# A two-layer hybrid trunk on one core: a shorter state recurrence, a token shift moved into attention, a dense product on split operands, and norm sums in four groups

### Which function is being tuned?

```python
def centred_token_shift(p, mu_prev, mu_next):        # over the tokens of each stream
    return p + mu_prev * (prev - p) + mu_next * (nxt - p)

def rwkv_scan(...):                                  # 4 heads of 64, both directions
    def step(S, inp):
        sa = jnp.einsum('bhvk,bhk->bhv', S, -kkt)
        S = S * wt[:, :, None, :] + sa[..., None] * (kkt * at)[:, :, None, :] + vt[..., None] * kt[:, :, None, :]
        return S, jnp.einsum('bhvk,bhk->bhv', S, rt)

def swiglu(h, w1, w3, w2):                           # w2 is 2816 x 1024 in the dense layer
    return (jax.nn.silu(h @ w1) * (h @ w3)) @ w2

def mixing_sublayer(x, l, shift, scale, gate, P, cache):
    h = rms_norm(x, nw[0]) * (1 + scale) + shift
    ...
    x = x + gate * rms_norm(concat([o_hg, o_mla, o_rw]) @ P['w_out'][l], nw[1])

def channel_sublayer(x, l, shift, scale, gate, P):
    h = rms_norm(x, nw[2]) * (1 + scale) + shift
    ...
    x = x + gate * rms_norm(f, nw[3])
```

### Which lines change?

Five things are rewritten; the expert layer is as it was.

1. RWKV's recurrence. A matrix M = I + (product of two known matrices) is formed for every chunk, along with a known addend, so that a step of the state is one product and one eviction. The prompt's and the sample's first steps go together: seven steps in place of ten. The intermediate vector `sa`, computed before for each step, becomes part of matrices known ahead.

```diff
-                                last = mm(ps[64 * e:64 * e + 64, 4 + 2 * (s % 2) + p, 0:64], ktok[r_, c, hc],
...
-                    known(0, 1).then_inc(S("rw_kn"), 1)
-                    pe.wait_ge(S("rw_kn"), at("rw_kn", l, d + 1))
-                    for s in range(10):
-                        q = order[s]
-                        c, cc = divmod(q, 2)
-                        r_ = slice(64 * cc, 64 * cc + 64)
-                        pe.wait_ge(S("rw_h"), at("rw_h", l, 10 * d + s + 1))
-                        for h in range(HEADS):
-                            p, e = divmod(h, 2)
-                            last = mm(ps[r_, 2 * e + p, 0:64], gt[64 * e:64 * e + 64, c, p, r_],
-                                      hin[64 * e:64 * e + 64, q, p], start=False, stop=True)
-                        last.then_inc(S("rw_sa"), 1)
-                        if s < 9:
-                            known(s + 1, 0)
-                        pe.wait_ge(S("rw_saf"), at("rw_saf", l, 10 * d + s + 1))
-                        for h in range(HEADS):
-                            p, e = divmod(h, 2)
-                            last = mm(ps[64 * e:64 * e + 64, 4 + 2 * (s % 2) + p, 0:64],
-                                      btok[r_, c, 64 * h:64 * h + 64], sa[r_, c, 64 * h:64 * h + 64],
-                                      start=False, stop=True)
-                        last.then_inc(S("rw_hu"), 1)
-                        if s < 9:
-                            known(s + 1, 1)
+                    for s_ in range(3):
+                        if s_ == 1:
+                            pe.wait_ge(S("rw_gtd"), at("rw_gtd", l, d + 1))
+                        else:
+                            pe.wait_ge(S("rw_gtf"), at("rw_gtf", l, 2 * d + 1 + s_ // 2))
+                        for c in RW_SETS[s_]:
+                            for p, e, cc in quarters:
+                                hc = slice(64 * (2 * p + e), 64 * (2 * p + e) + 64)
+                                out = rw_pair(RW_MT_BANK, c, cc)[rows[e], 64 * p:64 * p + 64]
+                                mm(out, ident[rows[cc], rows[cc]], ident[rows[cc], rows[cc]], start=True, stop=False)
+                                last = mm(out, gtok[rows[cc], c, hc], btok[rows[cc], c, hc], start=False, stop=True)
+                    last.then_inc(S("rw_mt"), 1)
+                    for c in range(NT):
+                        for p, e, cc in quarters:
+                            hc = slice(64 * (2 * p + e), 64 * (2 * p + e) + 64)
+                            out = rw_pair(RW_CC_BANK, c, cc)[rows[e], 64 * p:64 * p + 64]
+                            mm(out, btok[rows[cc], c, hc], sa[rows[cc], c, hc], start=True, stop=False)
+                            last = mm(out, ktok[rows[cc], c, hc], vtok[rows[cc], c, hc], start=False, stop=True)
+                    last.then_inc(S("rw_cc"), 1)
...
+                    def step(q, bank):
+                        for p in range(2):
+                            for e in range(2):
+                                last = mm(ps[rows[e], bank, 64 * p:64 * p + 64], mt[rows[e], q, p], hin[rows[e], q, p],
+                                          start=True, stop=True)
+                        last.then_inc(S("rw_hu"), 1)
...
+                    for i in range(RW_STEPS):
+                        pe.wait_ge(S("rw_h"), at("rw_h", l, 8 * d + i + 1))
+                        step(2 + i if d == 0 else 9 - i, 5)
+                        if i == 0:
+                            step(1 - d, 6)
+                        if i < NT:
...
+                    for cc in range(2):
+                        for a, b in ((0, 4), (4, 5)):
+                            n = b - a
+                            src = ps[:, RW_CC_BANK[cc if n == 4 else 2 + cc], 0:P * n].rearrange("p (c s v) -> p c s v", s=2, v=64)
+                            tt(cw[:, 2 * a + cc:2 * b:2], src, w_q[:, 2 * a + cc:2 * b:2].to_broadcast([P, n, 2, 64]), ALU.mult)
+                    ve.drain()
+                    cp(hin[:, 1 - d], cw[:, d])
+                    done("rw_h", l)
...
+                    def step(k, q, bank, dst):
+                        ve.wait_ge(S("rw_hu"), at("rw_hu", l, 8 * d + k + 1))
+                        for p in range(2):
+                            last = stt(dst[:, p], ps[:, bank, 64 * p:64 * p + 64], wend[:, p * 10 + q:p * 10 + q + 1], cw[:, q, p],
+                                       ALU.mult, ALU.add)
+                        return last
...
+                    for i in range(RW_STEPS):
+                        q = 2 + i if d == 0 else 9 - i
+                        if 0 < i <= NT:
+                            within(i - 1)
+                        elif i:
+                            ve.wait_ge(S("rw_q"), at("rw_q", l, d + 1))
+                            queries(0, 0, 4)
+                        step(i + (i > 0), q, 5, hin[:, q + 1 - 2 * d]).then_inc(S("rw_h"), 1)
+                        if i == 0:
+                            step(1, 1 - d, 6, rfin)
+                    queries(1, 0, 4)
+                    queries(0, 4, 5)
```

```diff
+                def tokens(k):
+                    i, part_ = divmod(k, 3)
+                    if i < 9 and part_ == 0:
+                        ts(slot(RW_R + i), slot(PJ_RW + i), slot(53)[:, i:i + 1], None, ALU.mult)
+                    elif i < 9:
+                        mu, da, db, sa_, sb_ = ((V_MUP, 1, 0, 0, 1), (V_MUN, 0, 1, 1, 0))[part_ - 1]
+                        for a, b in GROUPS:
+                            dst = slot(RW_R + i)[:, a + da:b - db]
+                            stt(dst, slot(PJ_RW + i)[:, a + sa_:b - sb_], V(l, mu + i), dst, ALU.mult, ALU.add)
+                    elif k == 27:
+                        for p in range(2):
+                            ts(slot(RW_KK + p), slot(RW_K + p), V(l, V_KK + p), None, ALU.mult)
+                    elif k == 28:
+                        tt(slot(RW_SQ, 2), slot(RW_KK, 2), slot(RW_KK, 2), ALU.mult)
+                    elif k == 29:
+                        for p in range(2):
+                            stt(slot(RW_RK[p]), slot(RW_R + p), V(l, V_RK + p), slot(RW_K + p), ALU.mult, ALU.mult)
...
+                        tokens(n - MH)
                     if n:
```

```diff
-                head_sums(8, "rw_ss", 2, l)
+                def inner(t, wcol, r_, b):
+                    for p in range(2):
+                        for hf in range(2):
+                            last = mm(ps[:, b + 2 * p + hf, 0:HALF], sw[r_, wcol + p * P:wcol + (p + 1) * P],
+                                      slot(t)[r_, hf * HALF:(hf + 1) * HALF], start=True, stop=True)
+                    return last
+                pe.wait_ge(S("rw_sh"), at("rw_sh", l, 1))
+                head_squares(RW_SQ, "rw_ss", l)
                 pe.wait_ge(S("rw_th"), at("rw_th", l, 1))
-                for p in range(2):
-                    for hf in range(2):
-                        last = mm(ps[:, 2 * p + hf, 0:HALF], sw[:, W_G2 + p * P:W_G2 + (p + 1) * P],
-                                  slot(48)[:, hf * HALF:(hf + 1) * HALF], start=True, stop=True)
-                last.then_inc(S("rw_g"), 1)
+                inner(RW_W, W_W2, rows[0], 0).then_inc(S("rw_wa"), 1)
+                head_spread(2, l)
+                pe.wait_ge(S("rw_sg"), at("rw_sg", l, 1))
+                inner(RW_A, W_A2, rows[0], 0).then_inc(S("rw_wa"), 1)
+                pe.wait_ge(S("rw_kn_ok"), at("rw_kn_ok", l, 1))
+                transposes(RW_V, 4, S("rw_vt"))
+                pe.wait_ge(S("rw_sg"), at("rw_sg", l, 2))
+                inner(RW_G, W_G2, slice(0, P), 0).then_inc(S("rw_g"), 1)
+                pe.wait_ge(S("rw_vf"), at("rw_vf", l, 1))
+                block_sums(RW_RK, 4, S("rw_bs"))
                 pe.wait_ge(S("rw_gf"), at("rw_gf", l, 1))
...
-                pe.wait_ge(S("rw_b"), at("rw_b", l, 1))
-                block_sums(10, 4, S("rw_bs"))
-                pe.wait_ge(S("rw_vf"), at("rw_vf", l, 1))
                 pe.wait_ge(S("rw_bf"), at("rw_bf", l, 1))
                 for d in range(2):
                     if d:
-                        pe.wait_ge(S("rw_yf"), at("rw_yf", l, NT))
-                    for t, wcol, b in ((46, W_W2, 0), (47, W_A2, 4)):
-                        for p in range(2):
-                            for hf in range(2):
-                                last = mm(ps[:, b + 2 * p + hf, 0:HALF], sw[rows[d], wcol + p * P:wcol + (p + 1) * P],
-                                          slot(t)[rows[d], hf * HALF:(hf + 1) * HALF], start=True, stop=True)
-                        last.then_inc(S("rw_wa"), 1)
+                        pe.wait_ge(S("rw_yf"), at("rw_yf", l, 1))
+                        inner(RW_W, W_W2, rows[d], 0).then_inc(S("rw_wa"), 1)
+                        inner(RW_A, W_A2, rows[d], 4).then_inc(S("rw_wa"), 1)
                     pe.wait_ge(S("rw_t"), at("rw_t", l, d + 1))
...
+                    if d == 0:
+                        ve.wait_ge(S("rw_ss"), at("rw_ss", l, 1))
```

(156 more changed lines are left out.)

442 lines of the change are left out of this document (230 added, 212 removed).

### What does the profiler show before the change?

One profiled execution on the slowest core, in us unless ns is written; L12 is line 12 of the kernel. 1 busy time (PEld: TensorE's weight loads), 2 busy tenths in 40 slices (PEclk: granted clock), 3 DMA queues, 4 the chain that ended last, 5 costly groups with the idle time before them and its releaser, 6 DMA issues.

```text
span 3156.4 us, 53084 instructions
## 1 busy us (share of the span) xinstructions
PE 2593.5 (82%) x23471; PEld 2248.0 (71%) x23471; DVE 1596.1 (51%) x2012; ACT 1106.4 (35%) x1347; POOL 42.0 (1%) x44
## 2 busy tenths in 40 slices
PE   7879859938678799999879769757776499999994
PEld 5669846838667799977669756646675378888883
DVE  6642264465643322200141455555544388888885
ACT  6641223521212311100031214421113367777773
POOL 0000000000000000000000000000000100000001
PEclk9889968968879899999989868977878699999996
DMA  8932100000001321211112100000000589999994
GB/s 324 354 118 81 67 3 2 1 1 3 3 34 61 147 80 66 80 67 54 54 35 73 54 3 2 1 1 2 3 3 1 218 350 395 398 395 398 395 387 173
DMA packets 63108, 385.56 MB, mean 122 GB/s; under 512 B 6640, under 2 KB 12720, under 8 KB 21808
## 3 DMA queue, kind: packets, MB, share of 16 engines
q1 hardware_dynamic: 53296, 343.95, 28.5%
q0 software_dynamic: 5328, 19.40, 1.6%
q10 hardware_dynamic: 4272, 19.06, 1.5%
HBM read 356.01 MB, written 26.38 MB: 121 GB/s over the span
## 4 chain that ended last, share of the span: by engine, by line
PE 75%; DVE 13%; ACT 5%; DVEq 2%; DMA 2%; issue 2%; POOL 0%; ACTq 0%; SPq 0%; POOLq 0%
PE ps L517 16%; PE ps L1096 12%; PE ps L521 8%; PE ps L1023 6%; PE ps L1100 6%; PE ps L751 3%; PE ps L762 2%; PE ps L864 2%; PE ps L862 1%; DMA ring<-stream_d 1%; PE ps L580 1%; ACT hi_r L1164 1%; PE ps L570 1%; PE ps L850 1%; DVE raw_r L1581 1%
## 5 line engine op out<-in xcount | busy, mean ns | idle before, releaser
L517 PE MATMUL ps<-work_r,work_r 128*128 128x320 f32 x3328 | 519.1, 314 | 84.7 <-DVE work_r L1607 84.7
L517 PEld LDWEIGHTS ps<-work_r,work_r 128*128 128x128 f32 x3328 | 500.4, 191 | 86.6 <-ACT work_r L1164 44.2
L1164 ACT ACTIVATE work<-ps 128x256 f32<-128x256 f32 (+9 forms) x479 | 199.9, 454 | 862.2 <-PE ps L875 182.7
L1096 PE MATMUL ps<-hi_r,sw_r 128*128 128x512 f32 x1632 | 398.2, 397 | 17.5 <-ACT hi_r L1164 10.7
L1096 PEld LDWEIGHTS ps<-hi_r,sw_r 128*128 128x128 f32 x1632 | 309.7, 191 | 82.4 <-issue 18.3
L1164 ACT ACTIVATE hi_r<-ring 128x2048 fp32r<-128x2048 f32 x152 | 284.5, 1906 | 81.2 <-PE ps L1100 60.6
L521 PE MATMUL ps<-work_r,work_r 128*128 128x320 f32 x1664 | 260.9, 309 | 0.0
L2099 DVE TENSOR_TENSOR raw_r<-ring,hi_r 128x2048 fp32r<-128x2048 f32 x104 | 233.6, 2288 | 38.4 <-ACT hi_r L1164 38.4
L521 PEld LDWEIGHTS ps<-work_r,work_r 128*128 128x128 f32 x1664 | 248.3, 188 | 0.0
L2099 DVE TENSOR_TENSOR raw_r<-work,hi_r 128x2048 fp32r<-128x2048 f32 x100 | 224.7, 2288 | 35.8 <-ACT hi_r L1164 35.8
L1164 ACT ACTIVATE work_r<-ring 128x1024 fp32r<-128x1024 f32 x108 | 113.5, 1055 | 296.6 <-PE ps L521 272.6
(11 more groups left out here) (323 smaller groups left out, 3612.8 us busy)
## 6 DMA issues: line engine op xcount, KB each, us to landing
ring<-stream_d SPq DMA_DIRECT2D x217, 1024.0 KB, 6.2
work<-stream_d SPq DMA_DIRECT2D x100, 1024.0 KB, 8.1
moe_x<-work POOLq DMA_DIRECT2D x17, 512.0 KB, 5.6
work<-moe_x SPq DMA_DIRECT2D x17, 512.0 KB, 10.0
moe_y<-work ACTq DMA_DIRECT2D x17, 512.0 KB, 7.9
sw<-sw_d ACTq DMA_DIRECT2D x2, 2336.0 KB, 10.1
x<-x_in ACTq DMA_DIRECT2D x1, 2560.0 KB, 10.6
y<-x SPq DMA_DIRECT2D x5, 512.0 KB, 3.5
```

Of the source, the lines that this page charges most:

```text
L517: mm(out, stat(hi, k), mov(x_, k, i), start=(k == 0 and x_ == 0), stop=False)
L1096: mm(ps[:, bank, :], a[:, k * P:(k + 1) * P], moving(w_, k), start=(k == 0 and a is hi), stop=False)
L1164: return act(dst, src, ACT.Copy)
```

### How long did it take before?

| what | value |
|---|---|
| median of 3 runs | 3154.36 us (3151.22 to 3154.8) |
| the profiled execution's own time | 3157.99 us |
| its span | 3156.4 us |
| TensorE busy | 2593.5 us (82%) |
| VectorE busy | 1596.1 us (51%) |
| ScalarE busy | 1106.4 us (35%) |
| GpSimd busy | 42.0 us (1%) |
| share of the chain that ended last | PE 75%, DVE 13%, ACT 5% |
| mean granted TensorE clock | 0.878 |

### What happened to the run time?

Run time went down by 5.1%.

| | before | after |
|---|---|---|
| median, us | 3154.58 (4 runs, 3151.22 to 3161.6) | 2994.96 (4 runs, 2992.21 to 2996.89) |
| ratio | | 0.9491, 95% interval 0.9473 to 0.9508 |
| span of the profiled execution, us | 3156.4 | 2990.6 |
| PE busy, us | 2593.5 | 2526.2 |
| VectorE busy, us | 1596.1 | 1609.2 |

The kernel became 160 us faster, where 179 were forecast. The end of attention is the end of its last output product; both directions are done where the head sums behind them start.

A forecast was written before the change was run, and what follows sets the result against it. One chain of dependent work was taken to set the time: TensorE in the dense product, alternating engines in RWKV and norms. Terms summed to about 187 us less, some taken off for unforeseen waits: 2975 us, range 2930 to 3035.

The forecast's parts named there:

- The recurrence: RWKV's state recurrence, from the last eviction before it to the next direction's first product: 12 us less, four times, 48.
- the 8 us charged on attention: Attention, bound by TensorE, takes in the token shift's pieces in VectorE's gaps: a charge of 4 us per layer.
- RWKV's start: From the token shift to the first decay product, 43 us before: 33 us less per layer, 66 in two.
- Dense product 2: Eleven weight pairs as rounded matmuls, 14.1 us against 17.33 each: 36 us less, 28 after sums and splits under it.
- the shorter tail behind it: Last norm behind the second dense product: a shorter tail, about 8 us less.
- The forming of the matrices and addends: Recurrence, each direction: forming M and the addends costs about 10 us.
- The seven steps: Recurrence, each direction: seven steps of about 1.4 us, another 10 us.
- The outputs: Recurrence, each direction: the outputs cost 5 us.
- The norms: Norms, with shorter reciprocal, copies off the path, weights split ahead and first sums hidden: 45 us less in all.
- The shorter factor: Norms: reciprocal from 4.15 to about 1.1 us; with neighbours and spreading product 3 us for each of the other six.
- GpSimd's copies: Eight ScalarE copies of 0.63 us leave the path of four norms that feed products: about 5 us each.
- The feared slower outcome: 32 GpSimd copies and 60 attention pieces hold their chains 4 us each: about 3330 us; slower given 0.03.

### Why was the prediction right, and where its terms were off?

The kernel became faster because work left the one dependent chain: 159.6 us by the medians, from 3154.58 to 2994.96, ratio 0.9491 (0.9473 to 0.9508). The largest cause that a run isolates is RWKV's token shift, moved under attention: with its 30 pieces put back behind attention alone the kernel took 3047.5 us, 52.5 more. Next is the second dense product on split operands: put back to plain float32 alone, the kernel took 3033.5 us, 38.5 more. The two make 91 of the 160 us. By the two traces, whose spans differ by 165.8 us, RWKV's two starts gave 70.4 us, the norms some 51.6 (10.6 of them open, see 6), the second dense product 27.1 and the recurrence 16.7.

The terms of the forecast added up to about 187 us, and 2975 us took off a little: 20 us too low. The recurrence alone gave 31 us less than its term; the 8 us charged on attention, which were hardly needed, and 4 us more at RWKV's starts made up for part of it.

1. RWKV's start was forecast at 33 us less a layer; it was 35.1 and 35.3, and the mechanism was right. With the shift put back behind attention the start took 28.3 and 26.9 us more, measured with 27 drains of VectorE between the pieces and so some 4 us high; the shift took 23.9 us there before the change. The new order of the products is the rest, 7 to 11 us a layer. The charge of 4 us a layer on attention was too much: attention is bound by TensorE, a step is 2.74 us with or without a piece, and all thirty cost 0.7 us a layer.

2. Dense product 2 was forecast at 36 us less, from 17.33 against 14.1 us a weight pair, with 8 us of it given back to the norm sums and splits put under it, so 28; and 8 us were expected from the shorter tail behind it. All of this held. A pair takes 14.3 us; from the first product to the end of the last are 164.9 us with six norm sums inside, against 192.0 of before without them, 27.1 less. From there to the norm's factor are 4.6 us (1475.91 to 1480.46) against 14.7 (1555.31 to 1569.96), 10.1 less, of which 3 are the shorter reciprocal. A norm sum in four groups takes 0.41 us inside that stage, against 1.09 us in the old form. For plain float32 the Trainium skill, "FP8 and Floating Point Precision", section "TensorE Precision Notes", states four passes through the array; here a product of 320 columns takes 17.33 / 32 = 0.54 us plain and 4.69 / 32 = 0.147 rounded, a ratio of 3.7, which agrees. So three rounded products, 0.44 us, cost less than one plain.

3. The recurrence was the mis-sized term: 48 us were forecast, 12 a direction, and the four directions gave 1.1, 3.0, 3.5 and 9.1 us, 16.7 in all, part of it under a higher granted TensorE clock (0.83 and 0.86 over the two layers' stretches, 0.78 before). In the first direction of layer 0, before the change, the steps took 26.5 us (752.36 to 778.89) and the outputs 11.1 (778.89 to 790.04).

The forming of the matrices and addends was set at 10 us and took 14.5 (709.48 to 723.97). The 80 products at its head were widened from 64 to 128 columns and take 4.58 us; their narrower form had taken 1.40 us, only 0.76 of it ahead of 752.36, where the forecast began to count. It names no term for the widening. What stands behind them took 9.9 us.

The seven steps were forecast at 1.4 us each, 10 in all. Up to the query products they took 10.6 (723.97 to 734.53), but not as forecast, and the total is partly luck: that stretch holds six steps, the seventh stands under the query products, and from the second on a step took 1.95 us. The step waited for its neighbours: 1.18 us of TensorE's scores within a chunk and 0.70 us of VectorE's mask took turns on one pair of PSUM banks, and the state's product waited in line behind them. The scores were slow too because the granted clock was 0.53 there; where it rose to 1.00, in the fourth direction, they took 0.74 us and a step 1.51. With two pairs of banks by turns a step took 1.27 us at the lower clock and 1.07 at the higher, the stretch fell from 10.6 to 7.2 us, and the kernel took 2985.2 us.

The outputs were set at 5 us and took 10.7 (734.53 to 745.20), about as long as before. So the state's own chain had been more than halved, but the forming stands ahead of it in line: 14.5 + 10.6 us against 26.5 for the steps of before. The outputs gave 0.4 us, and the triangular systems ahead took 55.2 us (654.27 to 709.48) against 54.3 (698.06 to 752.36).

4. The norms were forecast at 45 us and the 8 of the tail, 53, and gave 51.6 by the traces: 10.6 at the first norm, 6.3 from the output projection to product 2, 21.1 behind product 2 (48.2 less its own 27.1) and 13.6 ahead of the router. That the sum is so near is luck: the copies gave far less than the 20 us set for them and cost a wait besides, and the rest gave more. The shorter factor is right (4.15 us of reciprocal became 1.15). Behind product 2, from the second factor to layer 1's first high x low matmuls, are 16.0 us against 23.0; 2.3 of these 7.0 us are the copies', and the rest, which the weights split ahead should explain, no run took back alone. The step that failed is GpSimd's copies, said to take 5 us off each of four norms. With the copies back on ScalarE two of these norms grew by 2.3 and 1.8 us only. VectorE's products and remainders pace them almost as ScalarE did: 14.0 us for both (971.86 to 985.87) against 8 x 1.72 = 13.8 for ScalarE with the copies. And the copies have a cost that was not looked for: GpSimd runs in order, so in layer 0 its zero fill of the expert buffer starts behind them, and ScalarE, by a wait that the change put ahead of the first hidden tile's split, waits 16.9 us for that fill before the next weight split. TensorE stands idle for 12.2 us. With that wait moved by two tiles the kernel took 2984.2 us, with the copies on ScalarE 2984.9. So the copies on GpSimd together with that wait lose about 10 us by the medians, and without the wait they are worth next to nothing. The intervals of the ratios overlap the changed kernel's; what settles it is the stretch from output projection to product 2: 402.6 and 404.3 us in the two runs, against 417.1 changed and 417.1 to 419.4 in three other runs.

5. The feared slower outcome, copies and pieces that hold their chains by several us a step, did not come: the 30 pieces cost 0.7 us a layer.

6. Of the 10.6 us before the first projection little can be claimed. That stretch is the same program in the changed kernel and four of its variants, and it took 198.0 to 215.9 us in their profiles. How much the hidden first sums brought stays open.

### What carries over to other kernels?

A serial step that is made shorter by half is only worth what the work interleaved with it allows: before counting steps, put the longest loop through one buffer beside them, and add what must be formed ahead of them: here 14.5 us of forming stood before 10.6 us of steps. Elementwise work is free inside a stage that another engine bounds, as long as the engine still waits in each period; read that wait from the timeline (here 0.56 us in 2.74). And an engine that looks idle may have a task later in its order on which somebody else waits: follow what stands behind the slot that new work is given.

### What did the runs show of the hardware?

GpSimd's cast of a 128x640 tile took 0.72 us while VectorE multiplied an SBUF tile by one in PSUM, and 3.55 / 3 = 1.18 us while VectorE subtracted two SBUF tiles. VectorE's subtractions suffered too: four in a row beside the casts took 5.02 us (978.56 to 983.58), 1.26 each (the last ran partly beside a memset of GpSimd), against three in 2.29 us, 0.76 each, with GpSimd silent. In the timeline of the changed kernel:

```profile
973.98 0.72 POOL L514 CAST work_r<-work 128x640 fp32r<-128x640 f32 x1 [487.77 <-ACT work L1351]
...
978.56 1.33 DVE L1765 TENSOR_TENSOR work_r<-work,work_r 128x640 fp32r<-128x640 f32 x1
...
983.58 1.55 DVE L1765 TENSOR_TENSOR work_r<-work,work_r 128x640 fp32r<-128x640 f32 x2
```

and of the kernel with the copies on ScalarE:

```profile
971.57 2.29 DVE L1772 TENSOR_TENSOR work_r<-work,work_r 128x640 fp32r<-128x640 f32 x3
```

The Trainium skill, "Trainium Architecture — The Big Picture", section "What this means for kernel authors", names one port pair shared by VectorE and GpSimd as the only contention on the engines' side of SBUF, and calls it an exclusive lock. Both engines' longer times agree with a shared port, though these runs do not tell an exclusive lock from another form of sharing.

A norm sum of the same 640 columns took 0.41 us as four products on 32 columns of the array each and 1.09 us as two products on all 128, so the four groups ran partly beside one another.

TensorE's granted clock fell to 0.53 in the recurrence's steps of the changed kernel, where TensorE waited 0.4 us for VectorE in each step of 1.95, and 32 small score products took 1.16 to 1.18 us; at 1.00, in the fourth direction, the same products took 0.74 us. A short dependent loop pays for the lower clock as well as for its waits.
